# Expert weights loaded in chunks that hold one row step of both experts, and 128-row products that spread the heads' values

**Trace summary.** How to read it: one execution, slowest core, us unless ns; L and a number is a source line. 1 busy time by engine, 2 the same in 40 slices (tenths; PEclk the granted TensorE clock), 3 DMA queues, 4 the chain that set the end, 5 groups by cost and what they waited for, 6 DMA issues and landing times.

```text
span 1465.6 us, 21942 instructions
## 1 busy us (share of the span) xinstructions
PE 1389.4 (95%) x8524; PEld 815.9 (56%) x8525; DVE 585.9 (40%) x1304; ACT 381.3 (26%) x643; POOL 206.9 (14%) x305
## 2 busy tenths in 40 slices
PE   7999999999999999999899899999999989889996
PEld 6998888888999444434434345343443443434432
DVE  6788887877443254312312123131221231212214
ACT  5557777766322241001001000010100100100002
POOL 4034454536810000000000000000000000000000
PEclk9999999999999999999999999999999999999999
DMA  8434555555454789999999999999999999999996
GB/s 263 133 121 151 150 178 153 173 169 147 158 158 144 316 344 386 428 429 429 428 428 429 429 428 426 429 427 386 424 428 428 429 428 429 429 428 428 428 424 235
DMA packets 124889, 482.91 MB, mean 330 GB/s; under 512 B 7197, under 2 KB 95325, under 8 KB 99929
## 3 DMA queue, kind: packets, MB, share of 16 engines
q1 hardware_dynamic: 86752, 459.16, 77.7%
q10 hardware_dynamic: 35904, 18.88, 4.4%
q0 software_dynamic: 2160, 3.87, 0.8%
HBM read 470.55 MB, written 11.34 MB: 329 GB/s over the span
## 4 chain that ended last, share of the span: by engine, by line
PE 69%; DMA 23%; DVE 3%; ACT 2%; issue 1%; SPq 1%; POOL 1%; ACTq 0%; POOLq 0%; DVEq 0%
DMA ring_b<-in_w_gu 19%; PE bank L1482 18%; PE bank L1688 11%; PE bank L1291 8%; PE bank L970 4%; PE bank L961 4%; PE bank L1409 4%; PE bank L942 3%; DMA ring<-in_w_gu 3%; PE bank L966 2%; PE bank L963 2%; PE bank L1520 2%; PE bank L1310 2%; PE bank L1200 1%; PE bank L1570 1%
## 5 line engine op out<-in xcount | busy, mean ns | idle before, releaser
L1482 PE MATMUL bank<-ring_b,xe 128*64 128x512 f32 x1168 | 324.1, 613 | 38.2 <-DMA ring_b<-in_w_gu 30.0
L1482 PEld LDWEIGHTS bank<-ring_b,xe 128*64 128x64 f32 x1168 | 103.7, 141 | 234.3 <-issue 233.5
L1482 PE MATMUL bank<-ring,xe 128*64 128x512 f32 x720 | 215.5, 596 | 3.1 <-DMA ring<-in_w_gu 3.1
L1688 PE MATMUL bank<-ring,actT 128*64 128x512 f32 x672 | 198.6, 595 | 0.0
L1821 ACT ACTIVATE swi<-swi 128x256 f32<-128x256 f32 x65 | 27.0, 417 | 549.0 <-DVE swi L2805 518.2
L2846 DVE TENSOR_TENSOR hid<-hid,bank 128x512 f32<-128x512 f32 (+1 forms) x90 | 57.7, 681 | 225.6 <-PE bank L1434 207.8
L1291 PE MATMUL bank<-rounded,ring_r 128*128 128x320 f32 x912 | 133.7, 307 | 1.7 <-DVE ring_r L2628 1.7
L1291 PEld LDWEIGHTS bank<-rounded,ring_r 128*128 128x128 f32 x912 | 132.8, 188 | 2.6 <-DVE ring_r L2628 2.4
L914 POOL TENSOR_TENSOR kept<-take 128x256 bf16<-128x256 bf16 x15 | 9.2, 612 | 829.6 <-PE bank L1670 829.6
L1482 PEld LDWEIGHTS bank<-ring,xe 128*64 128x64 f32 x720 | 68.4, 137 | 64.7 <-issue 64.7
L1688 PE MATMUL bank<-ring_b,actT 128*64 128x512 f32 x224 | 98.7, 594 | 4.0 <-ACT actT L2204 4.0
(11 more groups left out here) (421 smaller groups left out, 2026.6 us busy)
## 6 DMA issues: line engine op xcount, KB each, us to landing
ring_b<-in_w_gu SPq DMA_DIRECT2D x76, 2048.0 KB, 16.6
ring<-in_w_gu SPq DMA_DIRECT2D x48, 2048.0 KB, 16.7
ring<-in_w_down SPq DMA_DIRECT2D x45, 2048.0 KB, 18.1
ring<-in_w_in SPq DMA_DIRECT2D x32, 1024.0 KB, 5.4
ring_b<-in_w_down SPq DMA_DIRECT2D x15, 2048.0 KB, 15.8
arena<-in_state_ssm ACTq DMA_DIRECT2D x16, 512.0 KB, 4.9
out<-arena ACTq DMA_DIRECT2D x16, 512.0 KB, 3.6
ring<-in_w_branch_ssd SPq DMA_DIRECT2D x8, 1024.0 KB, 5.1
```

What stands on the lines that cost most here:

```text
L1482: mm = pe.matmul(bank[q][side(h), :], xe[:, j, side(h)], moe_slot(2 * i + h, first)[:, 2 * FF * k + 512 * q:2 * FF * k + 512 * q + 512], s ...
L1688: mm = pe.matmul(bank[4 + half][side(h), :], actT[:, f, side(h)], w[:, D * k + 512 * half:D * k + 512 * half + 512], start=False, stop=(f ...
```

**Starting point.**

- median of three executions: 1468.93 us (1466.63 to 1472.8)
- the profiled execution: 1467.76 us, its span (first to last instruction) 1465.6 us
- PE busy: 1389.4 us, 95% of the span
- weight loads of PE (PEld), DVE, ScalarE (ACT), GpSimd (POOL) busy: 56%, 40%, 26%, 14%
- moved by DMA: 482.91 MB, of which queue q1 (SP) 459.16 MB
- chain of work that ended last: PE 69%, DMA 23% of the span

**Reference program.**

```python
a_cum = jnp.cumsum(a.reshape(bsz, nc, q, SSD_HEADS), axis=2)            # per head, over the chunk's rows
seg = a_cum[:, :, :, None, :] - a_cum[:, :, None, :, :]
decay = jnp.exp(jnp.where(causal, seg, -jnp.inf))
...
def expert_block(args):                                                  # for every block of rows of one expert
    xb, e = args
    gu = xb @ w_gu[e] + b_gu[e]                                          # 1024 -> 2048
    glu = jnp.minimum(gu[:, 0::2], SWIGLU_LIMIT)
    lin = jnp.clip(gu[:, 1::2], -SWIGLU_LIMIT, SWIGLU_LIMIT)
    act = glu * jax.nn.sigmoid(SWIGLU_ALPHA * glu) * (lin + 1)
    return act @ w_down[e] + b_down[e]                                   # 1024 -> 1024
```

**Change tried.** A chunk is still 2 MB in the same six slots, but now it belongs to both experts: its first 8 KB in each partition are expert 0's and its second 8 KB expert 1's, for **one** row step of `w_gu` (chunks 0 to 7) or **two** of `w_down` (8 to 11). `load_chunk` issues two DMAs of 1 MB for a chunk, each with packets of 8 KB that are every second 8 KB of the expert's rows; `slot_full` counts 32 for a chunk. PE waits for one chunk at each row step of `gate_up` (`j`) and at every second step of `down`, and counts it used right behind. In pair 7 a chunk is counted used only behind `more_slots`, since both experts' rows lie in it. In the last pair only chunks 10 and 11 differ: they hold four row steps of one expert each, in halves with packets of 2 KB, as before.

```diff
-LAST_WHOLE = 2 * GU_CHUNKS - 2
+LAST_WHOLE = PAIR_CHUNKS - 2
+PIECE = GU_ROWS * FF
...
-            count = n * 32 + (filled[s] + 16 * (c // MOE_RING + 1))
+            count = n * 64 + (filled[s] + 32 * (c // MOE_RING + 1))
...
+            def load_chunk(c, experts, first=False):
+
+                dst, full = moe_slot(c, first), first_full(c) if first else slot_full[sem_of(c)]
+                rows_t, i = (gu_t, c) if c < KD else (down_t, c - KD)
+                at = slice(PIECE * (i % 2), PIECE * (i % 2) + PIECE)
+                for h in range(2):
+                    sp.dma_start(dst[:, PIECE * h:PIECE * h + PIECE],
+                                 rows_t[i // 2][:, bass.ds(experts[h], 1), at].rearrange("p e n -> p (e n)")
                                  ).then_inc(full, 16)
...
-                    load_chunk(c, experts[c % 2], c // 2)
+                    load_chunk(c, experts)
...
                 for hh in range(2):
-                    r = slice(2 * H * hh, 2 * H * hh + 2 * H)
-                    mm = pe.matmul(bank[3 + hh][:, 0:T], pick_head[r, 2 * j + hh:2 * j + hh + 1].to_broadcast([2 * H, P]),
-                                   head_parts[r, :], start=True, stop=True)
+                    mm = pe.matmul(bank[3 + hh][:, 0:T], pick_head[:, 2 * j + hh:2 * j + hh + 1].to_broadcast([P, P]),
+                                   head_parts, start=True, stop=True)
...
-                    elif k == 0:
-                        for h in range(2):
-                            pair_chunk_ready(pe, n, 2 * i + h, more16, first)
+                    pair_chunk_ready(pe, n, j, more16, first)
                     for q in range(4):
                         for h in range(2):
-                            mm = pe.matmul(bank[q][side(h), :], xe[:, j, side(h)],
-                                           moe_slot(2 * i + h, first)[:, 2 * FF * k + 512 * q:2 * FF * k + 512 * q + 512],
+                            at = PIECE * h + 512 * q
+                            mm = pe.matmul(bank[q][side(h), :], xe[:, j, side(h)], moe_slot(j, first)[:, at:at + 512],
                                            start=False, stop=(j == KD - 1))
-                            if q == 3 and k == GU_ROWS - 1:
-                                mm.then_inc(chunk_used, 1)
                         if j == KD - 1 and q < 3:
                             mm.then_inc(S["gu_psum"], 1)
+                    mm.then_inc(chunk_used, 1)
...
+            def down_row(f, h, half, first=False):
+
+                at = PIECE * h + D * (f % 2) + 512 * half
+                return moe_slot(KD + f // 2, first)[:, at:at + 512]
...
-            link(dve.tensor_copy(head_parts[2 * H:3 * H, :], acumT[0:H, :]))
-            link(dve.tensor_tensor(head_parts[3 * H:4 * H, :], acumT[0:H, :], head_parts[0:H, :].bitcast(F32), ALU.subtract))
+            link(dve.memset(head_parts[2 * H:4 * H, :].bitcast(F32), 0.0))
```

More of the change, by code:

```diff
@@ L645, in _, with load_extra_chunk @@
+            def load_extra_chunk(c, e):
+                rows_t, i = (gu_t, c) if c < GU_CHUNKS else (down_t, c - GU_CHUNKS)
+                sp.dma_start(moe_slot(c), rows_t[i][:, bass.ds(e, 1), :].rearrange("p e n -> p (e n)")
+                             ).then_inc(slot_full[sem_of(c)], 16)
             sp.wait_ge(S["merged"], 8)
@@ L1455, in combine_last, with gate_up @@
                               start=False, stop=True).then_inc(S["cm_psum"], 1)
-            def gate_up(n, more16, first=False, before_it=False, last=False, extras=None, double=False, inputs=False):
+            def gate_up(n, more16, first=False, before_it=False, extras=None, double=False, inputs=False):
                 if first:
@@ L1653, in down_last @@
                     for h in range(2):
-                        last_piece_ready(pe, 2 * (GU_CHUNKS + 1) + h, half, more16)
+                        last_piece_ready(pe, LAST_WHOLE + h, half, more16)
                     for f in range(DOWN_ROWS, KD):
-                        mm = down_step(f, half)
+                        at = D * (f - DOWN_ROWS) + 512 * half
+                        for h in range(2):
+                            mm = pe.matmul(bank[4 + half][side(h), :], actT[:, f, side(h)],
+                                           moe_slot(LAST_WHOLE + h)[:, at:at + 512], start=False, stop=(f == KD - 1))
                     mm.then_inc(chunk_used, 1)
@@ L1676, in down @@
                 for f in range(KD):
-                    j, k = f // DOWN_ROWS, f % DOWN_ROWS
-                    if k == 0:
-                        for h in range(2):
-                            pair_chunk_ready(pe, n, 2 * (GU_CHUNKS + j) + h, more16, first)
+                    if f % 2 == 0:
+                        pair_chunk_ready(pe, n, KD + f // 2, more16, first)
                     if f % 4 == 0:
@@ L1686, in down @@
                         for h in range(2):
-                            w = moe_slot(2 * (GU_CHUNKS + j) + h, first)
-                            mm = pe.matmul(bank[4 + half][side(h), :], actT[:, f, side(h)],
-                                           w[:, D * k + 512 * half:D * k + 512 * half + 512],
+                            mm = pe.matmul(bank[4 + half][side(h), :], actT[:, f, side(h)], down_row(f, h, half, first),
                                            start=False, stop=(f == KD - 1))
-                            if k == DOWN_ROWS - 1 and half == 1:
-                                mm.then_inc(chunk_used, 1)
+                    if f % 2 == 1:
+                        mm.then_inc(chunk_used, 1)
                     if f == 3 and first:
@@ L1810, in _ @@
                 block_of(n, more * 16, extras=more)
-            gate_up(NP - 1, more * 16, before_it=True, last=True, extras=more)
+            gate_up(NP - 1, more * 16, before_it=True, extras=more)
             down_last(more * 16)
```

133 lines of the change are left out of this document (46 added, 87 removed).

**After the run.** The edit hardly moved the run time (+0.41%).

The changed kernel takes 1474.65 us (median of 14 executions, 1472.87 to 1478.55), the kernel before 1468.49 us (14 executions, 1466.63 to 1472.82): 1.0041 times as long, with a 95% interval of 1.0033 to 1.005. That is 6.2 us more, and within the half per cent named in the prediction, whose sum ends 6.0 us above the execution that it started from.

A forecast was written before the change was run, and what follows sets the result against it. The prediction took the weight loads as the bound, with PE running at their pace (428 GB/s). It summed 1467.76 + 13.7 - 3.5 - 3.5 - 0.7 = 1473.8 us, range 1465 to 1481.

The forecast's parts named there:

- Term 1: Expert weight loads: packets of 8 KB in place of 16 KB cost 0.080 us on each of 171 loads, +13.7 us.
- by landings: Packet price read from the ends of PE's waits in the last pair: 0.076 us more for 2 MB.
- by rate: Packet price read from 421 GB/s at 1418 to 1434 us: 0.087 us more for 2 MB.
- by packets: Packet price read from packet counts and durations, 624 against 612 ns: 0.1 us more for a chunk.
- The first rival: Expert loads: the packets' price is small, 0 to 4.6 us, giving 1460.1 to 1464.7 us; chance 0.12.
- The third: Expert loads: packets cost more in a long stream, 17.1 us and somewhat more, giving 1477 to 1480 us; chance 0.09.
- Term 2: First pairs: earlier slot release shrinks the hole at 530 to 540 us, so all that follows is earlier, -3.5 us.
- Term 3: Pairs 7 and 8: earlier issue of pair 8's ninth load closes the hole from 990 to 1040 us, -3.5 us.
- the second rival: Pair 8's third and fourth loads: the stall stays or moves there, giving 1477.3 to 1480.8 us; chance 0.14.
- Term 4: Scan, `heads(j)`: two full 128-row products take 0.295 us in place of 0.34 for two of 64 rows, -0.7 us.

The follow-up runs named there:

- chunks only: The changed kernel with the products of the heads' values as before (64 rows each): 1474.71 us against 1468.21 for the kernel before, ratio 1.0047.
- the first experiment: The kernel before, each load of 2 MB cut into two of 1 MB with packets of 8 KB: 1478.48 us against 1467.48, ratio 1.0072.
- pair-0-and-8 run: The kernel before with the change's chunks and 8 KB packets in pairs 0 and 8 only, plus its heads: 1465.14 us against 1468.21, ratio 0.9984.
- pair 8 alone: The kernel before with the change's chunks and 8 KB packets in pair 8 only, heads as before: 1466.29 us against 1468.51, ratio 0.9984.
- unbroken memory: The changed kernel, each 1 MB load reading one unbroken stretch of memory: 1473.41 us against 1468.21 for the kernel before.
- heads only: The kernel before with only the 128-row products of the heads' values and the fill of zeros: 1466.79 us against 1467.48, ratio 0.9997.
- pairs 0 and 1: The kernel before with the change's chunks and 8 KB packets in pairs 0 and 1 only, heads as before: 1465.24 us against 1468.51, ratio 0.998.
- pairs 0, 1 and 8: The kernel before with the change's chunks and 8 KB packets in pairs 0, 1 and 8, plus its heads: 1464.36 us against 1468.51, ratio 0.9974.

**Why the prediction was right, point by point.**

**Term 1, the packets: +13.7 forecast.** In the column "chunks only" the loss is 6.4 us over 80 loads from pair 1 to pair 7, 0.080 each, and 5.2 over the 71 from pair 9 to pair 14, 0.074. With those in pair 8 that makes some 13 us for the 171 loads. Of the three readings that by landings was right (0.076), that by rate close (0.087), that by packets too high (0.1). That last one counted the packets of 16 us only; sixteen packets more in that window, one for each engine, would have made its price nothing. The same count over 113 us of the changed kernel gives 2 x 311 - 612 = 10 ns for 16 KB, 0.08 us for a chunk. The first rival (a small price) falls with the first experiment, and so does a result by the rule of the Trainium skill's page "DMA: Bandwidth & Descriptors", section "Rules for kernel authors" (128 partitions, 1 MiB): loads in packets of 16, 8 and 4 KB all keep to it, and the rates are 428, 422 and 410. The third (dearer in a long stream) falls by the lap, 59.67 us where 59.7 was named.

**Term 2, the first pairs: -3.5 forecast.** The stream gained 3.4 (changed) and 3.8 us (chunks only). The pair-0-and-8 run adds what the step did not say: the gain is kept only because pair 1 releases finely too.

**Term 3, pairs 7 and 8: -3.5 forecast.** From the end of pair 7 to pair 9 the stream gained 2.6 us (chunks only) while 13 loads cost 1.0 more, so 3.6 without the packets; 2.6 in the changed kernel's one profile, with its dip of 1 us. The hole is closed in both. The runs also show what the step did not count as a gain, that the slower stream alone brings 2.0 of the 3.6 (first experiment). So behind the slower stream the finer release is worth 1.6; by itself, with the stream at its old rate, it closes the hole too (pair 8 alone: 2.5 us, 3.5 with the price of its packets).

The stall of the second rival did not come in "chunks only", where no load of pair 8 is later than 5.05 us behind the one before it, nor in the run with unbroken memory. In the changed kernel's profile it came in small, 1 us of it, at the place that the rival named. The traces show why. The trace keeps the time of each of the sixteen counts of a load (`slot_full` counts 16 for one DMA), one for each DMA engine, and PE waits for the last. In the changed kernel's profile the last engine was 2.5 us behind the one before it from 600 us to the start of pair 7, in the other two 0.3 us at most. PE entered pair 7 3.7 us later than in "chunks only" (926.07 against 922.34) while the stream was only 1.0 later, and gave its slots back as much later. So the dip is that execution's, but the margin was as thin as the prediction called it: 2.7 us more of lag used it up.

**Term 4, the heads: -0.7 forecast.** 16 x 0.05 = 0.8 in the chain, if each `heads(j)` gains what the one shown does (the median record of the 32 products fell from 407 to 308 ns); in the time it cannot be told from nothing.

**What the sum left out: the end.** The last 4 MB took 12.1 us before, and 13.4 (changed) and 13.0 (chunks only) after. In both kernels they are the same four loads. One-microsecond stretches at the end of the stream show what differs. Before, the DMA share falls from full to nothing in three rows:

```profile
1446.00:1447.00 1.00, 1.00 (x6) 0.35 (x4) 0.00 (x0) 0.00 (x0) 0.00 (x0) 1.00 0.70 268
1447.00:1448.00 1.00, 0.65 (x4) 0.00 (x0) 0.00 (x0) 0.26 (x1) 0.00 (x0) 1.00 0.45 172
1448.00:1449.00 1.00, 0.00 (x0) 0.00 (x0) 0.54 (x1) 0.43 (x1) 0.00 (x0) 1.00 0.07 27
```

With the change:

```profile
1454.00:1455.00 1.00, 1.00 (x7) 0.36 (x5) 0.00 (x0) 0.00 (x0) 0.00 (x0) 1.00 0.70 270
1455.00:1456.00 1.00, 1.00 (x7) 0.36 (x5) 0.00 (x0) 0.00 (x0) 0.00 (x0) 1.00 0.43 166
1456.00:1457.00 1.00, 1.00 (x6) 0.16 (x2) 0.00 (x0) 0.00 (x0) 0.00 (x0) 1.00 0.13 49
1457.00:1458.00 1.00, 0.04 (x2) 0.00 (x0) 0.14 (x1) 0.69 (x1) 0.00 (x0) 1.00 0.06 25
```

A share of 0.06 is one engine of sixteen: PE waits over a microsecond for a last engine that is behind the others. Each engine's own count of the last load says the same, in the ten traces in which the loads and products of the last pair run at their usual pace. In five (changed, chunks only, unbroken memory, pairs 0 and 8, pair 8) the last engine ends the last load 0.8 to 1.3 us behind the one before it, and the last 4 MB took 13.0 to 13.4 us. In the other five (before, packets 8k, heads only, pairs 0 and 1, pairs 0, 1 and 8) that distance is 0.1 to 0.4 us, and the last 4 MB took 11.7 to 12.2 us.

What puts an engine behind can be read in the same counts. In the steady stretches the engines keep their distances from load to load within some hundredths of a microsecond, until one of them steps back by about 1.5 us in a single load and stays there. At each such step the trace has one packet of 16 KB in queue q8, which the profile lists as "instruction" (so presumably the program's own code); it takes 1.0 to 1.1 us. Five of these steps in the last pair, in us behind the first engine to be done:

```
run             packet at   the engine that it fell on   the last engine
pair 8           1419.05        2.98 -> 4.43              3.30 -> 4.43
pairs 0, 8       1420.14        3.10 -> 4.80              3.82 -> 4.80
chunks only      1423.23        2.29 -> 3.81              2.71 -> 3.81
pairs 0, 1       1437.37        0.02 -> 1.55              3.00 -> 3.00
pairs 0, 1, 8    1435.00        0.51 -> 2.07              2.24 -> 2.23
```

Where it fell on an engine that was late already, that engine became the last, and the end waits for it; where it fell on an early one, nothing was lost. In the changed kernel's profile two such packets, at 572.82 and 599.30 us, fell on the engine that was the last already. Where the stream runs dry many engines change their distance at once (in the run with pairs 0 and 1 from 4.1 us between first and last at 983 us to 2.1 at 1008), and the five runs with a short end are those in which a stretch in pair 8 or 9 ran dry by more than the changed kernel's dip of 1 us. Whether that decides on which engine the last such packet falls was not tried and stays open.

**The sum.** +13 - 3.6 - 3.6 - 0.8 + 1.1 = +6.1, against 6.2 by the medians and 6.0 forecast. The mechanisms of the four terms are those that the runs show, each within 1 us. The end was not in the sum at all, and the excess of term 1 nearly cancels it: that the sum came out closer than its parts is luck, and the spread of single executions (1472.87 to 1478.55) is far wider than that agreement.

**What to carry to other kernels.**

Where a stream of weights is the path, look for the stretches in which it does not run at its full rate, and make the release of buffers finer there; elsewhere a finer release buys nothing and its smaller packets cost. Price the packets by the distance of landings over a long stretch of the same trace, not by the durations of single packets: those, 614 and 313 to 314 ns, would give 0.1 us for 2 MB where the landings give 0.08. And a gain in a stream counts only if the next stage of buffers can follow: the 3 us of pair 0 were lost in pair 1 until that was made finer too. A load is there when the last of its engines is done, so the end of a stream can cost a microsecond that no rate shows.

**What the runs showed of the hardware that was not expected.**

- Each packet costs about 9 ns beside its bytes (if a completion write counts like a packet), in a range where one might take packets for large: 428 GB/s at 16 KB, 422 at 8 KB, 410 at 4 KB.
- Loads of 1 MB onto 64 partitions keep all DMA engines busy and move 214 GB/s, half the rate. The Trainium skill, page "DMA: Bandwidth & Descriptors", section "The descriptor swizzle", says of a load of 1 MiB onto 128 partitions that partitions 0 to 63 are written through the even ports and 64 to 127 through the odd ones. Half the rate would fit half of the ports, but no run here shows the ports.
- Products of 64 columns: 32 records in turn on the two halves took 7.02 us, 32 in runs of eight on one half 12.22.
- One 16 KB packet of the instruction queue on a DMA engine puts that engine about 1.5 us behind the other fifteen, and while the queue is not empty it stays there: 2.5 us from 600 us to pair 7 in the changed kernel's profile. Every load waits for it.
